# Differential and biased attention pairs alternated within a query tile, with the sub-norms and their turns moved

## The diff under test

The list of a tile's pairs is no longer four differences and then four with a bias, but one of each in turn, a difference first. A tile's norm of the differences waits for its seventh pair instead of its fourth, and stands two pipeline steps later. Of the two turns of a tile's results, that of the biased pairs now comes first and that of the differences second; the first one stands one step later than before. An attribute that nothing read is dropped.

```diff
@@ class Attend
-                self.joint0 = take("joint", 0)
@@ def ab_pairs
-            return b_units + a_units
+            return [u for two in zip(b_units, a_units) for u in two]
@@
         attend = Attend(units, s_ab, turned_ab)
-        subs = [SubNorm(t, (aa_out, attend.base + 8 * t + 4)) for t in range(TT)]
+        subs = [SubNorm(t, (aa_out, attend.base + 8 * t + 7)) for t in range(TT)]
         out_items = []
         for t in range(TT):
-            for m in (4, 0):
+            for m in (0, 4):
                 at0 = AQ if m == 0 else BQ
                 need = (aa_out, attend.base + 8 * t + 8) if m == 0 else (sub_done, t + 1)
@@
         for t in range(TT):
-            side += [(8 * t + 8, (subs[t], 0)), (8 * t + 9, (subs[t], 1)), (8 * t + 10, o_steps[2 * t])]
+            side += [(8 * t + 10, (subs[t], 0)), (8 * t + 11, (subs[t], 1)), (8 * t + 11, o_steps[2 * t])]
             side += [(8 * t + 12, o_steps[2 * t + 1])]
         in_order(beside(steps_of(attend), side, per=2))
```

## The computation

```python
def mix_window_diff(...):                 # layer 0 of the second block
    ...
    y_a = windowed attention with a_sink over 8 heads (2 heads of keys and values)
    y_b = sweep_blocks(lambda q_blk, n: diff_attend(q_blk, k_all, v_all, lam), bq, Q_BLOCK)
    y_b = rms_norm(y_b, b_sub_norm) * (1.0 - lam_init)
    y = jnp.concatenate([y_a.reshape(B, S, -1), y_b.reshape(B, S, -1)], axis=-1) @ w_out
    ...                                   # and the same for the context's queries
```

## Baseline

| what | value |
|---|---|
| time, median of 3 runs | 2590.28 us (2585.96 to 2595.58) |
| the profiled execution's own time | 2593.13 us |
| its span, on which all shares rest | 2591.3 us |
| TensorE matmuls busy | 2494.1 us (96%) |
| VectorE busy | 1335.6 us (52%) |
| ScalarE busy | 1035.0 us (40%) |
| first attention, from its first score matmul to the first matmul of the output projection | 1253.10 to 1368.13 us |

### Its profile

The page is one execution under the profiler, slowest core; times in us unless marked ns, Lnnn a source line. Parts: engine busy times, 40 slices in busy tenths (PEclk is TensorE's granted clock), DMA queues, the critical chain, the costliest instruction groups (busy, mean ns, idle before and its releaser), DMA issues. The chain is left out here.

```text
span 2591.3 us, 37219 instructions
## 1 busy us (share of the span) xinstructions
PE 2494.1 (96%) x15710; PEld 2161.8 (83%) x15710; DVE 1335.6 (52%) x2198; ACT 1035.0 (40%) x1660; POOL 0.2 (0%) x4
## 2 busy tenths in 40 slices
PE   7999999989999999999888999999999998988999
PEld 6998789978998888888567888888888887878999
DVE  6657454655554333456886433335333337846553
ACT  5534444444433223146562322213222226744443
POOL 0000000000000000000000000000000000000000
PEclk9999999999999999999998999999999999999999
DMA  8986733488862333335102333333333336502564
GB/s 307 306 266 215 244 122 99 139 311 303 313 227 87 94 96 97 98 114 187 58 1 66 90 98 98 98 98 90 98 98 97 95 93 171 186 18 66 175 183 147
DMA packets 146727, 372.28 MB, mean 144 GB/s; under 512 B 20330, under 2 KB 67074, under 8 KB 146562
## 3 DMA queue, kind: packets, MB, share of 16 engines
q1 hardware_dynamic: 146274, 369.59, 44.4%
q10 hardware_dynamic: 288, 0.31, 0.1%
HBM read 368.71 MB, written 1.15 MB: 143 GB/s over the span
## 5 line engine op out<-in xcount | busy, mean ns | idle before, releaser
L298 DVE TENSOR_TENSOR weights_lo<-weights_raw,weights_hi 128x1024 fp32r<-128x1024 f32 (+2 forms) x547 | 657.4, 1212 | 485.0 <-ACT weights_hi L292 482.9
L350 PE MATMUL psum<-normed_hi,weights_hi 128*128 128x256 f32 (+2 forms) x2664 | 884.1, 332 | 22.6 <-DVE normed_lo L629 6.5
L350 PE MATMUL psum<-normed_lo,weights_hi 128*128 128x256 f32 (+2 forms) x2664 | 869.9, 327 | 0.0
L350 PE MATMUL psum<-normed_hi,weights_lo 128*128 128x256 f32 (+2 forms) x2664 | 869.3, 326 | 0.0
L292 ACT CAST weights_hi<-weights_raw 128x1024 fp32r<-128x1024 f32 (+2 forms) x547 | 562.7, 1035 | 374.1 <-DMA weights_raw<-in_w_down 254.3
L350 PEld LDWEIGHTS psum<-normed_hi,weights_hi 128*128 128x128 f32 (+1 forms) x2664 | 512.0, 192 | 86.0 <-issue 35.1
L350 PEld LDWEIGHTS psum<-normed_lo,weights_hi 128*128 128x128 f32 (+1 forms) x2664 | 513.2, 193 | 41.5 <-issue 1.2
L350 PEld LDWEIGHTS psum<-normed_hi,weights_lo 128*128 128x128 f32 (+1 forms) x2664 | 512.9, 193 | 40.7
L350 PE MATMUL psum<-hidden_hi,weights_hi 128*128 128x512 f32 (+1 forms) x594 | 217.6, 366 | 0.0
L350 PE MATMUL psum<-hidden_hi,weights_lo 128*128 128x512 f32 (+1 forms) x594 | 217.1, 365 | 0.0
L350 PE MATMUL psum<-hidden_lo,weights_hi 128*128 128x512 f32 (+1 forms) x594 | 217.0, 365 | 0.0
(11 more groups left out here) (264 smaller groups left out, 2724.1 us busy)
## 6 DMA issues: line engine op xcount, KB each, us to landing
weights_raw<-in_w_gu SPq DMA_DIRECT2D x220, 512.0 KB, 3.6
weights_raw<-in_w_down SPq DMA_DIRECT2D x110, 512.0 KB, 3.6
arena<-in_w_mod SPq DMA_DIRECT2D x72, 512.0 KB, 7.1
weights_raw<-in_w_x SPq DMA_DIRECT2D x24, 512.0 KB, 7.4
resid<-in_w_mod SPq DMA_DIRECT2D x24, 512.0 KB, 7.6
normed_raw<-in_w_mod SPq DMA_DIRECT2D x24, 512.0 KB, 6.9
under_normed_hi<-in_w_mod SPq DMA_DIRECT2D x24, 512.0 KB, 7.2
weights_raw<-in_w_qk SPq DMA_DIRECT2D x24, 512.0 KB, 3.7
```

What stands on the lines that cost most here:

```text
L298: ve.tensor_tensor(w_lo[:, c % RING, a], w_raw[:, c % RING, a], w_hi[:, c % RING, a].bitcast(F32), ALU.subtract).then_inc(lo_ready, 1)
L350: last = te.matmul(out, a, b, start=start and n == 0, stop=stop and n == 2)
```

## Timing with the edit

Run time went up by 0.54%.

The changed kernel took 2605.43 us (median of 6 runs, 2599.82 to 2607.37) against 2588.45 us of the kernel before (6 runs). The ratio is 1.0054 with a 95% interval of 1.0037 to 1.0071, so it is slower by about 14 us. A second comparison of the same two kernels gave 1.0054 again (1.0038 to 1.007).

The account below looks back on a forecast made before the run. The prediction took TensorE as the bound: 8 us off in the first attention, 4 us given back in its tail, so -4 us (0.15%) to 2586 us, between 2577 and 2595; within 0.5% had chance 0.85.

Parts of the forecast that it names:

- TensorE sets the end: Whole kernel: TensorE bounds the time, so the change is worth only its lower idle time in the first attention, 115 of 2591.3 us.
- what TensorE idles less: First attention: the whole gain is less TensorE idle time, since the change adds and removes no instruction.
- the 7.3 us of waiting for a difference's combined weights: First attention: TensorE waited 7.3 us, 6 times, longest 2.4 us, for combined weights; 5 to 7 us were to go.
- 8 us off for the stage before its tail: First attention before its tail: 5 to 7 us less waiting plus perhaps 2 us of start-up and slow-clock time, summed as -8.
- a difference's short TensorE work beside a biased pair's long one: Alternated pairs: biased pairs have twice the transposes and keep TensorE busy, so most of the 7.3 us can go.
- the uneven work of VectorE: VectorE's unchanged work comes in lumps: one step holds both biased minima (2 x 0.75 us), the second map's copy and the combination.
- The way to the other side: Middle of first attention: VectorE's lumps cost each difference's transposes about 0.6 us, 16 times; with 4 us of tail, 2600 us.
- the norm and the turn at the end give back 3 to 4 us: Tail of first attention: last norm (about 4.5 us, partly hidden) and its turn now come last, giving back 3 to 4 us.
- 2 us of start-up and slow-clock time: First attention: perhaps 2 us more saved in TensorE's start-up and slow-clock time, besides the shorter waits.

## Review

### Why the prediction was wrong

The cause, by the runs: once differences and biased pairs alternate, each norm or turn step that stands ahead of a biased pair lengthens the one row of VectorE work that a difference's transposes on TensorE wait for, and the change placed the norm's first half and the last turn just there. (A row is what VectorE does, in program order, in one pipeline step.) With only these steps of the first three tiles shifted so that they stand ahead of differences, the alternated kernel took 2588.29 us, ratio 0.9989 to the kernel before (0.9976 to 1.0003). With the same distances and each step one earlier, ahead of biased pairs, it took 2608.06 us, ratio 1.0067. The change itself is at 1.0054. Moving the norms and turns as in the change, with the pairs in their old order, gave 2596.69 us, ratio 1.0023: 4.6 of the 11.6 us by which the change lengthened the first attention come without the alternation, and the other 7.0 need both.

- That TensorE sets the end, and that the change acts in the first attention alone: right. The stage took 115.0 us before and 126.6 after, and 126.59 when the changed kernel was profiled a second time; the program behind it took the same within 0.5 us (1223.2 and 1222.8 us). That the change is worth what TensorE idles less was half of it only: idle time grew by 5.8 us, and the same matmuls took 5.8 us longer besides.

- That most of the 7.3 us of waiting for a difference's combined weights can go, 5 to 7 us off: this is the step that failed. The waits rose to 15.4 us, and where the sum had 8 us off for the stage before its tail, this part took 9.6 us more. Even with the norm and turn steps ahead of differences the waits were 7.9 us, no less than before. The prediction set a difference's short TensorE work beside a biased pair's long one, and took for granted that this evens out. It named the uneven work of VectorE, but left only 0.3 to 2.3 of the 7.3 us standing for it. In the step with biased minima VectorE has these minima (2 x 0.75 us), the copy of an earlier biased pair's second map (0.6) and the combination (1.2), and in the other step a reduction (1.2) and small operations. Before, the four differences of a tile stood together: only the last combination stood behind biased minima, only the first one behind a copy, and none behind both. The norm and a turn stood ahead of such shorter rows, and behind those of the first tile TensorE waited 0.53 and 1.30 us for the combination:

```profile
1299.93 0.66 PE L1661 MATMUL psum<-const,arena 128*128 128x128 f32 x4 [0.53 <-DVE arena L1750]
...
1303.91 0.66 PE L1661 MATMUL psum<-const,arena 128*128 128x128 f32 x4 [1.30 <-DVE arena L1750]
```

- The way to the other side, that the lumps on VectorE make each difference's transposes wait about 0.6 us, 16 times: right in kind and near in size for a step with nothing else in it. The alternated kernel with its norm and turn steps ahead of differences waited 7.9 us in 12 times for the combination; one of them, in the first tile beside the norms of the queries, was 3.2 us, and the other eleven average 0.43 us. With these steps ahead of the minima, nine waits besides that one average 1.3 us (15.3 - 3.2 = 12.1 us). That term had no price in the sum: the prediction counted the norms and turns in the tail alone and didn't ask ahead of which pair they stand in the other three tiles. Its 2600 us for this way doesn't follow from its own terms either: nothing won in the middle and 4 us of tail give 2594 us, and 16 waits of 0.6 us alone, 9.6 us, give 2600.

- That the norm and the turn at the end give back 3 to 4 us: right in direction, too large. From the last scores to the projection it took 13.6 us instead of 11.6, 2.0 us more. With the norms and turns moved and the pairs in their old order it was 1.6 us more. The prediction had only one turn last in the kernel before; both stood behind the last pair there already (their first transposes at 1363.28 and 1365.55 us).

- That perhaps 2 us of start-up and slow-clock time go as well: the wrong way round. The same 608 matmuls took 5.8 us longer (100.38 for 94.59), half of the stage's loss. TensorE fell to 1.2 GHz after a wait of 1.96 us for the combination, which began 7 us after the end of one of 1.52 us: the granted clock was 1.00 in the 6.1 us up to the end of the wait and 0.60 in the 8.6 us after it. Between the start of the stage and its tail this happened three times in the changed kernel, after waits of 3.21, 1.96 and 2.49 us for the combination, with 24.9 us at a mean clock of 0.56 to 0.60 behind them (each line has the stretch, its length, the busy time of TensorE's matmuls, weight loads, VectorE, ScalarE and GpSimd with counts, the granted clock, and the share of the DMA queues with GB/s):

```profile
1269.80:1278.34 8.54, 8.54 (x40) 6.82 (x41) 7.00 (x18) 3.28 (x9) 0.00 (x0) 0.60 0.01 2
...
1307.55:1316.19 8.64, 8.64 (x41) 6.80 (x41) 4.34 (x13) 3.06 (x7) 0.00 (x0) 0.60 0.01 3
...
1352.33:1360.02 7.69, 7.58 (x33) 5.51 (x34) 6.10 (x21) 3.96 (x13) 0.00 (x0) 0.56 0.00 0
```

- In the kernel before it happened twice there, after a wait of 1.98 us for ScalarE's part of a turn and one of 1.95 us for the combination, with 9.9 us behind them:

```profile
1282.12:1285.14 3.02, 3.02 (x8) 1.19 (x8) 0.00 (x0) 0.60 (x1) 0.00 (x0) 0.50 0.00 0
...
1343.52:1350.35 6.83, 6.83 (x28) 4.97 (x28) 5.36 (x17) 3.59 (x12) 0.00 (x0) 0.52 0.00 1
```

- So some waits of TensorE are paid a second time behind them, but not all: after a wait of 2.38 us in the kernel before (its transposes at 1269.01 us) and one of 2.05 us in the changed one (1336.45 us) the granted clock stayed at 1.00.

- The Trainium skill, "TensorE: Matmul & The Clock Gate", section "A second HAM failure mode: psum-queue depth-cycling", tells of a kernel in which frequent short idles between groups of matmuls made the clock go up and down. The traces here agree: in the two alternated kernels that differ by one pipeline step in the place of the norm and turn steps, no wait was longer than 3.2 us, and the one with seven waits for the combination over 1 us has the lower granted clock, 0.82 against 0.94 in the one with a single such wait.

- The stage explains 11.6 us, the medians differ by 17 us, and the ratio says 14. The profiled execution of the changed kernel was the fastest of its six, 5.6 us under their median (2599.82 us), and 4.5 us shorter than the other profile ahead of the stage, where both kernels have the same instructions; that of the kernel before was 4.7 us above its median (2593.13 us). The executions of the change had mean granted clocks of 0.980 to 0.985 over the whole span, and the three slowest (2606.6 to 2607.4 us) had 0.980 or 0.981. What the rest is, further stretches at the low clock or the spread of the executions, is not shown.

- The combination's place behind the minima is not the whole cause: moving it ahead of the next pair's minima on VectorE helped in neither kernel. With the pairs alternated it took 2609.41 us, and TensorE waited 15.2 us for the copy that then stood last, in place of 15.4 us for the combination, while ScalarE waited 23.8 us for the minima, against 9.9. With the pairs in their old order it took 2607.31 us, because ScalarE waited 28.6 us for maxima that came later, against 10.3 us. A difference's transposes wait for the end of the whole row, and the maxima can't come later either. What the runs don't separate is how much of a norm or turn step's price is VectorE's own work and how much its wait for ScalarE in that step (0.65 us ahead of one norm's sum, 1.70 us ahead of one turn).

What stays open: how the alternation would do with the norm and turn steps ahead of differences and the turn of the biased pairs last as before, which would show the alternation's own worth without the 2 us of tail. It wasn't tried. With the tail in, it shortened the stage by 1.1 us, and the time was 0.9989 of before, with an interval that holds 1 (0.9976 to 1.0003).

### What to carry to other kernels

When two kinds of work are interleaved in a software pipeline, don't compare the engines' means over a period; write down for each step what stands on the helper engine between the event that it waits for and the result that the bounding engine needs, and keep every extra step (norms, turns, evacuations) out of the fuller of the two. The Trainium skill, "Perfetto Trace Analysis", section "Optimization Strategy", says that interleaving regimes with different busiest engines may help; here the same interleaving took the same time as the kernel before (ratio 0.9989, interval 0.9976 to 1.0003) or was 0.7% slower, by one pipeline step in the place of the side work. And count the waits of TensorE with the slower clock behind some of them: in this stage 5.8 us more of idle time came with 5.8 us more of matmul time.

### What the runs showed of the hardware

The clock's part was unexpected in its size. Between two kernels with the same instructions, alternated both and one pipeline step apart in the place of their norm and turn steps, 5.3 us more of idle TensorE time (24.71 against 19.46) went with 12.3 us more of matmul time (106.73 against 94.47), at a granted clock of 0.82 against 0.94. The longest single wait was 3.2 us in both. A single wait's length doesn't tell: the clock fell behind one of 1.95 us and stayed full behind one of 2.38 us in the same execution of the kernel before.
